# One inference step of a hybrid decoder layer: the halo's products in one tile with the first group's, a constant tile's products on TensorE in the first attention, and a new table of the work's order

## The chip, the cores and the metric

The kernel runs on all 8 cores of one Trainium2 chip. Every core does the same program on its own eighth of the positions; no core waits for another. The metric is the device time of one execution in microseconds, that of the slowest core. TensorE (PE) does the products, VectorE (DVE), ScalarE (ACT) and GpSimd (POOL) the rest; SyncE (SP), ScalarE and POOL issue the DMAs, each through a queue of its own.

## The reference

A layer for 16,384 prompt positions and 128 sample sequences of 8 positions, with 1024 features, in float32:

```python
h = rmsnorm(x, g_pre_mix)
q, k, v, u = split(h @ w_in)              # 512, 128, 128, 512 columns
q, k = rope(q, pos), rope(k, pos)
attn = sink_attention(q, k_all, v_all, window_mask, sinks)   # 8 heads of 64, 2 kv heads, window 128
pooled = pool_mix(u_ext, pos, pool_w, pool_scale)            # trailing means over 2, 4, 8, 16, less the token
mix = concat(rmsnorm(attn), rmsnorm(pooled)) @ w_out
x = x + rmsnorm(mix, g_post_mix)
ff = square(relu(rmsnorm(x, g_pre_mlp) @ w_up)) @ w_down     # 4096 hidden
x = x + rmsnorm(ff, g_post_mlp)
x = x + sigmoid(x @ w_ple_gate + b_ple_gate) * (p @ w_ple)
return x and the last keys, values and pooling inputs
```

Attention and pooling look back over the 127 and 15 positions before a position; for a sample sequence these come from given states.

## The kernel before

**Tiling.** A core has 2048 prompt positions in 16 tiles of 128, a halo tile (the 128 positions before its own, of which it needs k, v and the last 16 columns of u), and one sample tile (16 sequences of 8). They are worked in six groups, `GT`: tiles 1, 2 and the sample tile; then three tiles each, the last with two. A group has 384 columns (the last 256). Activations lie with features on partitions and positions along the free dimension, so a product has a 128x128 piece of a bf16 weight as the fixed operand and streams 384 columns; eight of them over the features make one output of 128 features in one PSUM bank.

**Weights.** w_in stays on chip in 11 pieces (`wi`), cast to bf16 by DMAs of POOL's queue at the start. All other weights pass through a ring of 1 MB slots (`ring0` to `ring2`; for the first group also `ring_ff` and `ring_x2`, which lie on space that is used later). At the first use a POOL DMA casts them, and SP writes them to a scratch in HBM; later uses are fetched by SP.

**Order.** The work is a list of steps (kind, group, index). `families()` (line 55) says how many steps each kind has, the table `PLAN` (74) gives each kind and part of a group a start and a step, and `order()` (196) sorts all by start + step x index. All engines walk this one list `ORDER`; each issues the instructions of its own kinds and waits by semaphores for what they need. So the table sets only the order on each engine; the start values are no times. SP and POOL issue their DMAs at places in the same list.

**The kinds of a group g**, in the order of the data: `xs` squares of x on ACT (L894) and their adds on DVE or POOL (`add_sq`, L610), `xm` the product with a tile of ones that sums them over partitions (L620), `xr` the reciprocal root on ACT (L883, L886), `h` (DVE, L1223). `q`, `k` (PE, L646), `u` (L677), `v` (L686); `qr`, `kr` the rotary of q and k on DVE (L1239 multiplies from PSUM, L1251 adds), `ue`, `ve` the evictions. `qk` the scores of an attention step (L732; sample L708, L716), `ex` their exponentials (ACT, L985, L987), `mk` the masks (POOL), `pv` the denominators and values (L759, L782; sample L769, L773), `pd` to `pa` their division and squares. `pool` the window sums (DVE), `pmm` their product (L798), `pe` its eviction and squares (L1008, L894). `cmP`, `cmA` the statistics of the two halves of mix and `cpr`, `car` their roots, `ct` the normalized halves, `out` the mixer's product (L820), `oe`. `m2`, `mr`, `m3` the residual of the mixer (DVE L1329, POOL L1437), `m4`, `m5`, `hr`, `m6` the next norm (`m6` L1335). `up` (L840), `re` relu on ACT (L1042, into one of three buffers `hr0` to `hr2`) and its square on DVE (L1349), `down` (L855), `fe` the eviction and squares, `dm`, `fr`, `x3` the second residual, `xb`, `gate`, `tn` the gated last term. `cm` are four copies from memory to memory of states, issued by POOL.

**The start.** DVE begins with `tv` (L1134 to L1146), the seven operations that make angles from the positions that a DMA brings, then the adds of `xs` of group 0; `hs`, `hm`, `hx`, `hh` make the halo's h in a tile `hH` of its own (L1189 to L1195), ahead of group 0's `h`. `tbs`, `tbc`, `tab` finish the rotary tables (ACT's sine; DVE L1149 to L1180). On PE the halo has two steps between q and k of group 0, `hk` (L658) and `hv`:

```python
for c in range(4):                      # u's last 16 columns
    for k in range(8):
        e.matmul(ps[:, 1, 128 + 16 * c:144 + 16 * c], lhsT=wi[:, 6 + c, k, :], rhs=hH[:, k, 112:128], ...)
for k in range(8):
    last = e.matmul(ps[:, 1, 0:128], lhsT=hH[:, k, :], rhs=wi[:, 10, k, :], ...)
```

(L666, L670); `hkr` turns the halo's k and `hve` evicts v and u.

## Time and profile before

| | |
|---|---|
| median of 3 runs (lowest to highest) | 933.32 us (930.62 to 939.85) |
| the profiled execution, its own time | 931.6 us |
| its span on the slowest core, core 0 | 930.0 us |
| spans of the eight cores | 921.4 to 930.0 us |
| mean granted clock of the cores | 0.943 to 0.952 |
| PE, DVE, ACT, POOL busy | 87%, 48%, 44%, 43% of the span |

All times below are of core 0, from the span's start. A row of the timeline has the begin of an instruction (or of several in one row), its duration, the engine and line, the operation with out<-in and the tile's sizes, the count, and in brackets how long the engine was idle before it and what released it. PE rows in which the clock is low show it by the duration of one product. The granted clock of a window is a share of 2.4 GHz.

### The profile page before, as it was taken

To read this page: it belongs to the slowest core of one execution; us is meant where nothing else is said; L and a number is where in the kernel's file an instruction comes from. 1 tells how busy PE (TensorE), PEld (TensorE's weight loads), DVE (VectorE), ACT (ScalarE), POOL (GpSimd) and SP (SyncE) were. 2 spreads that over 40 slices of the span, in tenths; PEclk is the share of its full clock that TensorE was granted. 3 is DMA by queue.
4 is the path that set the end of the run, shared out by engine and by line. 5 is a ranking of instruction groups with operands and counts; after the bars stand their busy time and mean duration, and the time that the engine had idled before them with its cause. 6 is when DMAs were issued, how large, how long until landed. Compare 5 with 4: busy or idle time off the path is not lost.

```text
span 930.0 us, 17459 instructions; the slowest of 8 cores (921.4 to 930.0 us)
## 1 busy us (share of the span) xinstructions
PE 809.8 (87%) x5184; PEld 475.1 (51%) x5184; DVE 448.5 (48%) x900; ACT 404.9 (44%) x852; POOL 395.8 (43%) x464
## 2 busy tenths in 40 slices
PE   0855947699689999999899999879999899999984
PEld 0432522355335555655456555445665556668753
DVE  3793695378941173672444673462482334024121
ACT  3146335443444365235646245634343644224332
POOL 4044376243533665214677014682323632311355
PEclk9875875999889999999999999999999999999999
DMA  8999569889978868623586424574526485568994
GB/s 171 197 220 225 104 101 113 234 144 215 219 187 163 252 224 265 215 78 136 174 272 224 156 91 142 203 231 165 199 76 205 159 256 207 195 211 286 285 228 179
DMA packets 28330, 176.81 MB, mean 190 GB/s; under 512 B 4528, under 2 KB 5808, under 8 KB 9904
## 3 DMA queue, kind: packets, MB, share of 16 engines
q1 hardware_dynamic: 20656, 139.63, 45.2%
q0 software_dynamic: 7296, 35.98, 23.1%
q8 instruction: 47, 0.77, 0.3%
q14 instruction: 43, 0.35, 0.1%
q10 hardware_dynamic: 288, 0.08, 0.1%
HBM read 176.00 MB, written 32.90 MB: 225 GB/s over the span
## 4 chain that ended last, share of the span: by engine, by line
PE 70%; DVE 8%; DMA 6%; POOL 5%; issue 5%; ACT 4%; ACTq 0%; POOLq 0%; DVEq 0%; SPq 0%
PE ps L855 25%; PE ps L840 23%; PE ps L646 5%; PE ps L866 3%; POOL accP L610 3%; PE ps L820 3%; PE ps L620 3%; PE ps L677 3%; DMA ring<-scr_gate 2%; PE ps L732 2%; DMA xbuf<-xin 2%; DVE h1T L1349 1%; DVE mixb L1329 1%; DMA th<-pos 1%; DVE ff L1354 1%
## 5 line engine op out<-in xcount | busy, mean ns | idle before, releaser
L855 PE MATMUL ps<-h1T,ring 128*128 128x384 bf16 (+1 forms) x1536 | 250.7, 320 | 3.0 <-ACT sq L894 1.9
L840 PE MATMUL ps<-rot,ring 128*128 128x384 bf16 (+1 forms) x1440 | 226.2, 319 | 10.3 <-ACT hr L1042 10.3
L855 PEld LDWEIGHTS ps<-h1T,ring 128*128 128x128 bf16 x1536 | 148.4, 98 | 100.8 <-issue 20.1
L840 PEld LDWEIGHTS ps<-rot,ring 128*128 128x128 bf16 x1440 | 141.3, 98 | 93.7 <-issue 15.6
L1349 DVE TENSOR_TENSOR h1T<-hr 128x384 bf16<-128x384 bf16 (+1 forms) x192 | 95.3, 508 | 133.1 <-ACT hr L1042 131.7
L1042 ACT ACTIVATE hr<-ps 128x384 bf16<-128x384 f32 (+1 forms) x192 | 89.1, 471 | 111.9 <-PE ps L840 74.8
L610 POOL TENSOR_TENSOR accP<-accP,sq 128x384 f32<-128x384 f32 (+1 forms) x102 | 100.4, 984 | 57.4 <-ACT sq L894 44.4
L610 POOL TENSOR_TENSOR accB<-accB,sq 128x384 f32<-128x384 f32 (+1 forms) x42 | 40.7, 970 | 141.7 <-ACT sq L894 141.0
L866 PE MATMUL ps<-rot,ring 128*128 128x384 bf16 (+1 forms) x384 | 67.3, 317 | 4.8 <-DMA ring<-scr_gate 2.1
L1424 POOL TENSOR_SCALAR_AFFINE_SELECT PT<-PT 128x512 bf16<-128x512 bf16 x32 | 24.9, 780 | 95.8 <-ACT PT L987 58.0
L820 PE MATMUL ps<-catT,ring 128*128 128x384 bf16 (+1 forms) x352 | 60.1, 327 | 4.2 <-DVE catT L1323 1.7
L1360 DVE SCALAR_TENSOR_TENSOR th<-th,ps 128x384 f32<-128x384 f32 (+1 forms) x48 | 25.5, 532 | 76.8 <-ACT th L1072 76.8
L1437 POOL TENSOR_TENSOR xbuf<-xbuf,mixb 128x384 f32<-128x384 f32 (+1 forms) x48 | 45.4, 982 | 29.4 <-DVE mixb L1329 29.4
L610 POOL TENSOR_TENSOR accX<-accX,sq 128x384 f32<-128x384 f32 (+1 forms) x35 | 33.9, 968 | 55.4 <-ACT sq L894 52.2
L646 PE MATMUL ps<-rot,wi 128*128 128x384 bf16 (+1 forms) x288 | 52.0, 336 | 4.9 <-DVE rot L1223 4.5
L1441 POOL TENSOR_TENSOR ff<-ff,xbuf 128x384 f32<-128x384 f32 x40 | 39.3, 1014 | 34.7 <-DVE ff L1354 34.7
L1335 DVE SCALAR_TENSOR_TENSOR rot<-xbuf,gcol,RA 128x384 bf16<-128x384 f32 (+1 forms) x48 | 34.9, 795 | 38.5 <-ACT RA L886 38.5
L866 PEld LDWEIGHTS ps<-rot,ring 128*128 128x128 bf16 x384 | 36.4, 97 | 30.5 <-issue 10.2
L987 ACT ACTIVATE PT<-ps 128x512 bf16<-128x512 f32 (+1 forms) x42 | 33.6, 801 | 41.3 <-PE ps L732 34.0
L894 ACT ACTIVATE sq<-ps 128x384 f32<-128x384 f32 (+1 forms) x102 | 48.3, 474 | 6.6 <-POOL accB L610 3.5
L820 PEld LDWEIGHTS ps<-catT,ring 128*128 128x128 bf16 x352 | 34.8, 100 | 29.5 <-issue 11.4
L894 ACT ACTIVATE sq<-xbuf 128x384 f32<-128x384 f32 (+1 forms) x84 | 40.2, 499 | 13.9 <-DVE accX L610 6.7
(182 smaller groups left out, 962.7 us busy)
## 6 DMA issues: line engine op xcount, KB each, us to landing
ring<-scr_dn SPq DMA_DIRECT2D x42, 1024.0 KB, 6.1
ring<-scr_up SPq DMA_DIRECT2D x40, 1024.0 KB, 6.5
ring<-scr_gate SPq DMA_DIRECT2D x12, 1024.0 KB, 5.9
ring<-scr_out SPq DMA_DIRECT2D x9, 1024.0 KB, 5.9
y<-ff POOLq DMA_DIRECT2D x20, 384.0 KB, 5.9
xbuf<-xin SPq DMA_DIRECT2D x4, 1536.0 KB, 12.4
ring<-w_down POOLq DMA_DIRECT2D x6, 1024.0 KB, 12.8
scr_dn<-ring SPq DMA_DIRECT2D x6, 1024.0 KB, 8.6
```

Of the source, the lines that this page charges most:

```text
L610: e.tensor_tensor(out=a[:, 0:n], in0=a[:, 0:n], in1=sq_of(ev)[:, 0:n], op=ALU.add).then_inc(s_acc.sem, 1)
L646: last = e.matmul(ps[:, pair + ab, 0:N], lhsT=wi[:, a + ab, k, :], rhs=rot_of(g, N)[:, k, :], start=(k == 0), stop=(k == 7))
L820: last = e.matmul(ps[:, 3 + i % 4, 0:M], lhsT=buf[:, (i % 4) * 1024 + k * 128:(i % 4) * 1024 + k * 128 + 128], rhs=v8(catT, M)[:, k, :], s ...
L840: last = e.matmul(ps[:, mlp_bank((kind, g, i)), 0:M], lhsT=buf[:, k * 512 + (i % 4) * 128:k * 512 + (i % 4) * 128 + 128], rhs=rot_of(g, M) ...
L855: last = e.matmul(ps[:, bank, 0:M], lhsT=buf[:, k * 128:(k + 1) * 128], rhs=h1T[:, k, 0:M], start=(k == 0), stop=(k == 31))
L866: last = e.matmul(ps[:, mlp_bank(("gate", g, i)), 0:M], lhsT=buf[:, (i % 4) * 1024 + k * 128:(i % 4) * 1024 + k * 128 + 128], rhs=rot_of(g ...
L894: e.activation(out=sq_of(ev)[:, 0:n], in_=src, func=AF.Square).then_inc(s_sq.sem, 1)
L1042: e.activation(out=hr[n % 3][:, 0:M], in_=ps[:, mlp_bank(("up", g, i)), 0:M], func=AF.Relu).then_inc(s_relu.sem, 1)
L1335: e.scalar_tensor_tensor(out=rot_of(g, M)[:, i, :], in0=x_all(g)[:, i, :], scalar=gcol[:, 8 + i:9 + i], in1=RA[:, 0:M], op0=ALU.mult, op1= ...
L1349: e.tensor_tensor(out=h1T[:, i, 0:M], in0=h, in1=h, op=ALU.mult).then_inc(s_h1.sem, 1)
L1437: e.tensor_tensor(out=v, in0=v, in1=v8(mixb, M)[:, i, :], op=ALU.add).then_inc(s_x2.sem, 1)
L1441: e.tensor_tensor(out=v, in0=v, in1=x_all(g)[:, i, :], op=ALU.add).then_inc(s_x3.sem, 1)
```

## The change

Four things are changed.

1. The halo's h and group 0's h lie side by side in one tile `h0` of 128 x 8 x 512 (columns 0 to 127 the halo). k of group 0 takes all 512 columns at once, u the last 400 (16 of the halo's), v all four tiles. The steps `hk`, `hv` and `hve` go. `hkr` waits for k; the evictions of u and v take the halo's columns along. Two scratch tiles of the pooling move, and `ring_ff` begins 4 KB later.
2. The seven operations `tv` are issued behind the last operation of group 0's h instead of at the head of DVE; with that the halo's h (`hh`) comes behind group 0's.
3. A new kind `wk`: 39 steps of 8 products of a constant 128x128 tile `wake` with itself, into a part of bank 0 that nothing reads. They wait for nothing but the engine's order, and stand between qk0.6 and out0.0 (first attention).
4. All numbers of the table are new, so that the order changes in all groups.

```diff
-    out += [(kind, 0, 1) for kind in ("hs", "hm", "hx", "hh", "hk", "hkr", "hv", "hve")]
-    out += [(kind, 0, 1) for kind in ("tv", "esk", "pwp", "wpl", "wpp", "so", "old", "tbs", "tbc")]
+    out += [(kind, 0, 1) for kind in ("hs", "hm", "hx", "hh", "hkr")]
+    out += [(kind, 0, 1) for kind in ("esk", "pwp", "wpl", "wpp", "so", "old", "tbs", "tbc")]
+    out += [("wk", 0, 38), ("wk", 1, 1)]
...
-    ("tab", 0, 0): (-24.54, 0.0), ("xm", 0, 0): (-2.98, 0.0), ("xr", 0, 0): (-124.31, 0.0), ("v", 0, 0): (201.82, 0.0),
...
+    ("tbs", 0, 0): (91.84, 0.0), ("tbc", 0, 0): (95.1, 0.0), ("wk", 0, 0): (763.59, 0.0), ("wk", 0, 1): (763.8, 0.0),
...
-    o_hb = o_ff + 8192
...
-    hH = at("hH", [128, 8, 128], BF16, o_hb)
...
+    h0 = at("h0", [128, 8, 512], BF16, o_ff - 16 * W)
...
+    wake = at("wake", [128, 128], BF16)
...
+                            if kind == "k" and g == 0:
+                                e.wait_ge(s_hh.sem, s_hh.at[k])
+                                last = e.matmul(ps[:, pair + ab, :], lhsT=wi[:, a + ab, k, :], rhs=h0[:, k, :],
+                                                start=(k == 0), stop=(k == 7))
...
                     if g == 0:
                         e.wait_ge(d_wi[6 + i].sem, 16)
+                        if i >= 2:
+                            e.wait_ge(s_hkr.sem, s_hkr.at[3])
                     for k in range(8):
-                        last = e.matmul(ps[:, UBANK[i], 0:N], lhsT=wi[:, 6 + i, k, :], rhs=rot_of(g, N)[:, k, :],
-                                        start=(k == 0), stop=(k == 7))
+                        last = e.matmul(ps[:, UBANK[i], 0:400 if g == 0 else N], lhsT=wi[:, 6 + i, k, :],
+                                        rhs=h0[:, k, 112:512] if g == 0 else h_of(g)[:, k, :], start=(k == 0), stop=(k == 7))
...
+                elif kind == "wk":
+                    for _ in range(8):
+                        e.matmul(ps[:, 0, 384:512], lhsT=wake[:], rhs=wake[:], start=True, stop=True)
...
                 elif kind == "hkr":
-                    e.wait_ge(s_hk.sem, s_hk.last)
+                    e.wait_ge(s_qp.sem, s_qp.at["k", 0, 0])
...
+                    if (g, i) == (0, 7):
+                        e.wait_ge(d_c["pos"].sem, 16)
+                        e.wait_ge(d_c["invf"].sem, 16)
+                        e.tensor_scalar(out=A, in0=A, scalar1=invf_t[:, 0:1], scalar2=None, op0=ALU.mult).then_inc(s_tabv.sem, 1)
...
+            e.memset(wake[:], 0.5).then_inc(s_init.sem, 1)
```

PE in group 0's projections: q (L646, in after L670), the halo's steps, k, u and v. In before the rows are

```order
L646 MATMUL ps<-rot_46,wi 128x384 x32
L658 MATMUL ps<-hH,wi 128x128 x16
L666 MATMUL ps<-hH,wi 128x16 x32
L670 MATMUL ps<-wi,hH 128x128 x8
L646 MATMUL ps<-rot_46,wi 128x384 x16
L677 MATMUL ps<-rot_46,wi 128x384 x32
L686 MATMUL ps<-wi,rot_46 128x128 x24
```

and in after

```order
L670 MATMUL ps<-h_77,wi 128x384 x32
L667 MATMUL ps<-h_77,wi 128x512 x16
L684 MATMUL ps<-h_77,wi 128x400 x32
L694 MATMUL ps<-wi,h_77 128x128 x32
```

so the three rows of `hH` are gone, and k, u and v stream 512, 400 and 128 columns of `h0`.

PE in the first attention, from the last score steps to the first denominators (`qT` x `ksT` sample scores, `rT` x `pw` the pooling's product, `accP` its statistics). In before

```order
L708 MATMUL ps<-qT,kT_66 128x2x128 x4
L716 MATMUL ps<-qT,ksT 128x2x8 x64
L708 MATMUL ps<-qT,kT_66 128x2x128 x4
L716 MATMUL ps<-qT,ksT 128x2x8 x64
L798 MATMUL ps<-rT,pw 128x384 x4
L620 MATMUL ps<-accP,ones_f 128x384
L759 MATMUL ps<-PT_57,ones_b 64x512 x2
L759 MATMUL ps<-PT_56,ones_b 64x512 x2
```

and in after, with the constant products between them,

```order
L716 MATMUL ps<-qT,kT_66 128x2x128 x4
L724 MATMUL ps<-qT,ksT 128x2x8 x64
L834 MATMUL ps<-wake 128x128 x24
L716 MATMUL ps<-qT,kT_66 128x2x128 x4
L724 MATMUL ps<-qT,ksT 128x2x8 x64
L806 MATMUL ps<-rT,pw 128x384 x2
L834 MATMUL ps<-wake 128x128 x32
L806 MATMUL ps<-rT,pw 128x384
L834 MATMUL ps<-wake 128x128 x8
L806 MATMUL ps<-rT,pw 128x384
L834 MATMUL ps<-wake 128x128 x80
L639 MATMUL ps<-accP,ones_f 128x384
```

Behind these rows another 8, 56 and 32 stand ahead of the three steps of denominators, 16, 32 and 24 ahead of the next two statistics and the mixer's product.

DVE at the second residual of the mixer, m31 (`mixb`), in the rotary of group 2's k (`rt`, `kT0`). In before

```order
L1251 TENSOR_TENSOR qT_65<-rt2_62,rt3_63 128x384
L1239 TENSOR_TENSOR rt0_60<-ps,cosT_70 128x384
L1239 TENSOR_TENSOR rt1_61<-ps,sinT_71 128x384
L1239 TENSOR_TENSOR rt2_62<-ps,cosT_70 128x384
L1239 TENSOR_TENSOR rt3_63<-ps,sinT_71 128x384
L1251 TENSOR_TENSOR kT0_66<-rt0_60,rt1_61 128x384
L1251 TENSOR_TENSOR kT0_66<-rt2_62,rt3_63 128x384
L1349 TENSOR_TENSOR h1T_50<-hr1_107 128x384
L1349 TENSOR_TENSOR h1T_50<-hr2_108 128x384
L1329 SCALAR_TENSOR_TENSOR mixb_59<-mixb_59,gcol_123,ps 128x384 x8
L1349 TENSOR_TENSOR h1T_50<-hr0_106 128x384
```

and in after

```order
L1262 TENSOR_TENSOR qT_65<-rt2_62,rt3_63 128x384
L1338 SCALAR_TENSOR_TENSOR mixb_59<-mixb_59,gcol_124,ps 128x384 x8
L1250 TENSOR_TENSOR rt0_60<-ps,cosT_70 128x384
L1250 TENSOR_TENSOR rt1_61<-ps,sinT_71 128x384
L1250 TENSOR_TENSOR rt2_62<-ps,cosT_70 128x384
L1250 TENSOR_TENSOR rt3_63<-ps,sinT_71 128x384
L1262 TENSOR_TENSOR kT0_66<-rt0_60,rt1_61 128x384
L1262 TENSOR_TENSOR kT0_66<-rt2_62,rt3_63 128x384
L1101 TENSOR_TENSOR sA_72<-ubuf_84 128x399
L1285 SCALAR_TENSOR_TENSOR rT_85<-sA_72,ubuf_84 128x384
L1288 COPY ubuf_84<-ubuf_84 128x16
L1358 TENSOR_TENSOR h1T_50<-hr1_105 128x384
```

so m31 has moved from behind kr2 and two squares of re0 (`h1T`) to ahead of kr2, and the window sums (`sA`) of group 2 come ahead of those squares. Of the other moves the prediction speaks of these: on PE v1 (24 products) stands between u1.0 and u1.1 to u1.3, not behind them; on ACT fe0.6 and fe0.7 stand behind all eight squares m42, not among the first three; on DVE m34 stands behind the square re3.15, not ahead of re3.0; on POOL the four copies `cm` stand ahead of m30's additions, not among m40's; the squares m41 begin behind re0.21 instead of re0.25.

## Rows read from the trace of the kernel before

**Rows 1.** The page, part 1: busy us, share of the span, instructions.

```profile
PE 809.8 (87%) x5184; PEld 475.1 (51%) x5184; DVE 448.5 (48%) x900; ACT 404.9 (44%) x852; POOL 395.8 (43%) x464
```

**Rows 2.** Windows: length; PE, PEld, DVE, ACT, POOL busy; PEclk; DMA share; GB/s.

```profile
46.00:48.00 2.00, 2.00 (x14) 1.22 (x13) 1.69 (x4) 0.47 (x2) 0.00 (x0) 1.00 1.03 185
56.00:58.00 2.00, 0.87 (x4) 0.16 (x4) 1.86 (x4) 0.98 (x1) 0.89 (x2) 0.52 1.02 250
200.00:250.00 50.00, 43.37 (x266) 24.86 (x263) 41.83 (x65) 19.19 (x45) 24.07 (x26) 0.97 1.00 211
250.00:300.00 50.00, 42.44 (x240) 21.03 (x240) 19.56 (x27) 22.47 (x42) 19.40 (x25) 0.90 0.77 185
300.00:400.00 100.00, 97.36 (x589) 57.72 (x588) 49.14 (x96) 42.19 (x88) 48.17 (x51) 1.00 0.73 232
```

**Rows 3.** The timeline of the start, DVE and PE.

```profile
11.67 0.29 DVE L1134 TENSOR_SCALAR th<-th,invf_t 128x146 f32<-128x146 f32 x1 [11.67 <-DMA th<-pos]
...
14.29 0.53 DVE L610 TENSOR_TENSOR accX<-accX,sq 128x384 f32<-128x384 f32 x1
...
19.47 1.62 PE L620 MATMUL ps<-accX,ones_f 128*128 128x384 f32 x2 [19.47 <-DVE accX L610]
...
23.68 1.66 DVE L1195 SCALAR_TENSOR_TENSOR hH<-xH,gcol,RXH 128x128 bf16<-128x128 f32 x6
25.26 4.31 DVE L1223 SCALAR_TENSOR_TENSOR rot<-xbuf,gcol,RX 128x384 bf16<-128x384 f32 x8
```

**Rows 4.** DMA issues of the first 13 us, median us to landing.

```profile
xbuf<-xin SPq DMA_DIRECT2D x2, 768.0 KB, 7.7
```

**Rows 5.** The timeline of PE and of VectorE in the first group's projections.

```profile
34.98 1.06 PE L658 MATMUL ps<-hH,wi 128*128 128x128 bf16 x16
...
40.16 1.01 PE L670 MATMUL ps<-wi,hH 128*128 128x128 bf16 x8
40.97 5.17 PE L646 MATMUL ps<-rot,wi 128*128 128x384 bf16 x16
45.97 5.36 PE L677 MATMUL ps<-rot,wi 128*128 128x384 bf16 x32
51.17 1.50 PE L686 MATMUL ps<-wi,rot 128*128 128x128 bf16 x24
...
35.80 0.56 DVE L1239 TENSOR_TENSOR rt<-ps,cosT 128x384 f32<-128x384 f32 x1
```

**Rows 6.** The timeline of PE in the first attention and the mixer's product.

```profile
65.25 0.61 PE L708 MATMUL ps<-qT,kT 32*128 32x256 bf16 x4 [1.38 <-ACT PT_x L987]
...
74.61 1.62 PE L620 MATMUL ps<-accP,ones_f 128*128 128x384 f32 x2 [3.00 <-POOL accP L610]
...
90.94 1.62 PE L620 MATMUL ps<-asum,ones_f 128*128 128x384 f32 x2 [1.84 <-ACT RX L886]
...
94.72 13.04 PE L820 MATMUL ps<-catT,ring 128*128 128x384 bf16 x60 [0.88 <-DVE catT L1323]
...
112.79 0.81 PE L620 MATMUL ps<-accP,ones_f 128*128 128x384 f32 x2
```

**Rows 7.** The timeline, 120 to 245 us, PE, POOL and VectorE.

```profile
122.49 5.28 PE L677 MATMUL ps<-rot,wi 128*128 128x384 bf16 x16 [3.69 <-DVE rt L1239]
...
219.90 7.65 POOL L1437 TENSOR_TENSOR xbuf<-xbuf,mixb 128x384 f32<-128x384 f32 x8
220.12 8.18 DVE L1349 TENSOR_TENSOR h1T<-hr 128x384 bf16<-128x384 bf16 x3
...
228.50 4.06 PE L840 MATMUL ps<-rot,ring 128*128 128x384 bf16 x24 [1.95 <-ACT hr L1042]
...
243.41 1.22 PE L620 MATMUL ps<-accP,ones_f 128*128 128x384 f32 x2 [3.02 <-POOL accP L610]
```

**Rows 8.** VectorE's squares of re in the page's part 5, and PE in up3.

```profile
L1349 DVE TENSOR_TENSOR h1T<-hr 128x384 bf16<-128x384 bf16 (+1 forms) x192 | 95.3, 508 | 133.1 <-ACT hr L1042 131.7
...
626.68 7.56 PE L840 MATMUL ps<-rot,ring 128*128 128x384 bf16 x37 [5.37 <-ACT hr L1042]
```

201 lines of the change are left out of this document (88 added, 113 removed), and 160 rows, old and new, of the table PLAN.

## Prediction

> **What bounds the kernel now.** I read the page first. TensorE is busy for 809.8 of 930.0 us [rows 1]. The windows say where the rest is: from 300 to 400 us PE is busy for 97.36 of 100 us at clock 1.00, so nothing is to be had there; from 200 to 300 us it is idle for 6.6 + 7.6 us; and in the first 100 us it waits and is slow at once [rows 2]. The two short windows show what goes before the clock's two levels: at 46 to 48 us, after PE had been without a gap, 1.00 (2.4 GHz); at 56 to 58 us, where PE works 0.87 of 2 us between ScalarE's exponentials, 0.52 (about 1.2 GHz). Then I followed the start in the timeline. VectorE's first instruction waits until 11.67 us for the DMA of the positions; only behind the table's seven operations do the seven adds of the x statistics run, from 14.29 us, and PE's first product comes at 19.47 us [rows 3]. Last I read PE in the first group's projections and attention [rows 5, 6], and the waits that follow [rows 7, 8].
>
> The profiled execution took 931.6 us (span 930.0), the median of three runs is 933.3. The sum is made against 931.6; I give the forecast 1 us more, half way to the median's level. About 1% (9.3 us) is what a measurement of this kernel can tell from no change.
>
> **The start.** Without the table ahead of them the adds are held only by x. Its two halves take a median 7.7 us from issue to landing [rows 4]; they are SP's first issues, and I put the landing of the second, later than the median, at some 11 us and the last add four pitches of 0.74 us later ((19.47 − 14.29)/7), at about 14.4. PE's 19.47 thus becomes 14.4 (bounds: 12.8, adds from the first half on without a pause; 19.5, if x is later than I think). h followed 19.47 by 5.8 us, of which 2.2 were the halo's eight operations (6 in 1.66 us) [rows 3] that now stand behind it, and by an estimate 0.6 the wait for the halo's root: h from 17.4 to 21.7. But then come the table's seven (11.67 to 14.29: 2.6), the halo's eight (2.2), and the rest of the table, 6.2 us in before from the end of h (29.57) to the first rotary operation at 35.80 [rows 3, 5]: 32.8. So 5 us of the 8 that h wins are given back, and 3.0 remain. The product q no longer sets anything: it ends near 27.
>
> **The halo's merge.** It removes PE's stretch from 34.98 to 40.97, 6.0 us: 16 + 32 + 8 products [rows 5]. The merged k waits until the rotary of the first q pair has read its bank (four operations of up to 0.56 us): 35.0. PE has then idled for 8 us, so I take its 16 products of 512 columns cold: 5.17/16 = 0.323 us for 384 columns gives 0.43, and 6.9 us; k ends at 41.9 instead of 46.1. u is 32 x 5.36/32 x 400/384 = 5.6 us if the clock is back, v 32 x 1.50/24 = 2.0. The first attention product starts behind v, at 49.5 instead of 52.6: **−3.1** (0 if u too is cold; −6 if the clock never falls).
>
> **The constant products.** No trace here shows them. The nearest rows are 24 products of 128 columns in 1.50 us (0.0625 us, full clock) and 8 in 1.01 us (0.126, half clock) [rows 5]; so 312 are 19.5 or 39.3 us of PE. What they can lie in is PE's idle time: 1.38 us before the last score step, 3.00 us before the statistics at 74.61, 1.84 us before those at 90.94 [rows 6]. The 24 between the last two score steps are at low clock, 3.0 us in a gap of 1.4: +1.5. The 80 before the statistics product start when the last pooled product is done, near 69, and end near 73.8; the chain of ScalarE and POOL that they wait for, 2.5 us earlier than before by an estimate (k's −4.2, less 1.5 for the 24), is ready at 72.1. The statistics come at 73.5 instead of 74.61. Behind it 8 + 56 + 32 cost more than the gaps they fill (−1 + 2 us), the warm statistics are 0.81 instead of 1.62 us [rows 6], and the sixteen, thirty-two and twenty-four in front of the mixer's product fill waits for ScalarE and VectorE. out0 begins at 92.3 instead of 94.72 with the full clock. Its 60 products took 13.04 us, 0.217 each, while 0.1675 is the full-clock price (5.36/32); part of the stretch was warm already. I take 11.2. End of out0: **−4.1**, the front's −3.1 included.
>
> **The new order up to 203 us.** PE waits 3.69 us for VectorE in the middle of u1 and then runs 16 products cold in 5.28 us, where they cost 2.7 at full clock [rows 7]. v1 (24 products, 1.5 us) now stands between u1.0 and the rest, which fills part of the wait and may keep the clock up. Against it, the four memory-to-memory casts go into POOL's queue ahead of the first residual additions, and x2's load is issued later. I take **−2** (bounds +2 and −5).
>
> **From 203 to 324 us.** Two waits stand alone here: 1.95 us at 228.50 for ScalarE's hr, and 3.02 us at 243.41 for POOL's sums [rows 7]. The first comes of VectorE: its three h1T products stand 8.18 us beside POOL's eight additions. Now the mixer's eight operations m31 stand ahead of kr2, whose four multiplications read PSUM, so POOL's additions run beside those and h1T comes behind. m4's squares are issued four steps earlier, which takes the second wait. Both are 5.0; the same shift moves out the pooling products of group 2 and the third group's h, and 3 of the 9 us that stay idle in these windows: **−8** (bounds −3, since only the two waits have a row, and −11).
>
> In the same place the Trainium skill speaks against the change: the page "SBUF — State Buffer", section "Who interferes with whom", says that VectorE's operations with two SBUF inputs and GpSimd's share a pair of ports as an exclusive lock, and that the loser blocks fully. The trace agrees: 2.7 us for one h1T beside the additions [rows 7], against 0.51 on the mean of all [rows 8]. By the row alone kr2 would hide m31; by the rule kr2's last two additions and the pooling sums, with two SBUF inputs, block as h1T did.
>
> **Later.** In ScalarE's order two evictions fe0.6 and fe0.7 now stand behind six squares m42, each paced by a POOL addition of 0.96 us (7.65/8) [rows 7], and PE's statistics for the first residual wait for them: at most 6 x 0.96 = 5.7, at least 0, since PE has products in hand; I take **+2.7**. In up3, m34 moves from ahead of re3's products to behind the sixteenth; PE's 5.37 us wait at 626.68 [rows 8] shrinks to some 2: **−3** (0 to −5). The remaining 500 us at 97% stay.
>
> Sum: −4.1 − 2 − 8 + 2.7 − 3 = −14.4; 931.6 − 14.4 + 0.8 = **918**.
>
> **Rivals.** *The constant products stay at half clock.* They cost 39.3 instead of 19.5 us, nearly all of the difference on the path, since the gaps are full already; out0 is no longer warm from its start (+1.8). −14.4 + 19.8 + 1.8 = +7.2: **939**, slower. For it: the clock falls in the attention where PE works half of the time [rows 2]. Against it: eighty in a row follow forty, and it was back at 46 us after a stretch without gaps. It decides at the 80 before the statistics: over 7 us there is this case.
>
> *The reorder gives nothing.* The DMA share is 1.00 from 200 to 250 us [rows 2]; if weights set the pace, the new order only moves the waits, and the two later terms nearly cancel: −4.1 − 2 gives **926**. For it: the casts of w_down and the x loads stand in that stretch. Against it: the waits of PE there name ScalarE and POOL, not a DMA.
>
> *The lock moves with the additions.* By the shared ports, as a mechanism of this kernel: m31 beside kr2 blocks its two additions and the pooling sums for 3 us, and m34 in the middle of re3 blocks h1T there as before. The 1.95 and the 3 are not won: −14.4 + 5 gives **923**.
>
> *The merge is hidden altogether*, as its price lies in the shadow of the table: the 3.0 of the start remain, and 919 results; I count it in the forecast's range.
>
> **How the numbers follow.** The forecast has 0.50 (911 to 922), the lock 0.14, the reorder for nothing 0.23, the half-clock products 0.13. Faster by over 1% means below 924: nine tenths of the forecast, half of the lock's case, a third of the one for nothing: 0.60. Slower by over 1% (above 942.6) needs the half-clock case at its worst: 0.07. Within 1%: 0.33. Eight in ten lie between 907 (all lower bounds that go together) and 936.
>
> **What would show it.** In the profile after: PE's first product near 14.4 us; h from 17.4; the first attention product near 49.5; the 80 constant products in about 5 us at clock 1.00 and not 10; out0's end near 103.5; no wait over 1.5 us at 225 and 240 us; a new wait of some 3 us near 328; the wait in up3 under 3. The prediction is wrong if the window from 60 to 92 us still shows clock 0.50, or if PE is still idle for 14 us between 200 and 300.

## The result, and the profile after

| | us |
|---|---|
| before, median of 18 runs (lowest to highest) | 932.01 (929.85 to 1015.86) |
| after, median of 18 runs | 927.94 (925.92 to 1025.16) |
| ratio after / before, 95% interval | 0.9957 (0.9945 to 0.9968) |
| predicted | 918 (907 to 936) |

The change makes the kernel faster by 0.43%, 4 us, where 14.4 were forecast: the sign was right, the size not. In some executions of several of these kernels a few cores show a granted clock of 0.81 for some 160 us; the ratios leave these out, except that no_wk's is made of such executions alone and merge_wk's has one among its four, and where too few others are left for a ratio (lean_wk, wk_early, wk_late) the others are given one by one and stages are read on the other cores.

The profiled execution of after took 925.92 us (span 924.4 on core 2). The page's part 1, busy us, share of the span and instructions:

```profile
PE 819.9 (89%) x5447; PEld 489.8 (53%) x5448; DVE 440.8 (48%) x900; ACT 407.8 (44%) x851; POOL 395.4 (43%) x465
```

TensorE is busy 10.1 us longer than in [rows 1] in a span 5.6 us shorter. Windows, first one of before (columns as in [rows 2]),

```profile
60.00:92.00 32.00, 15.89 (x206) 7.39 (x205) 16.55 (x33) 18.04 (x36) 18.05 (x20) 0.50 0.98 239
```

then of after:

```profile
60.00:92.00 32.00, 25.91 (x455) 22.06 (x454) 8.11 (x19) 15.93 (x33) 16.30 (x18) 0.86 1.00 236
...
200.00:250.00 50.00, 46.48 (x278) 26.23 (x276) 40.45 (x74) 21.26 (x48) 27.78 (x29) 0.93 0.97 209
250.00:300.00 50.00, 40.22 (x228) 20.52 (x227) 11.17 (x20) 23.26 (x44) 18.20 (x23) 0.91 0.80 193
```

From 60 to 92 us the clock is 0.86 instead of 0.50 and PE is busy for 25.91 us instead of 15.89: the constant products fill waits and bring the full clock back for most of the stretch. From 200 to 300 us PE idles for 3.5 + 9.8 = 13.3 us, against 14.2 in [rows 2]: the gain sought there is nearly absent, and the second half is worse than before.

The start, timeline of after, DVE and PE, which answers to [rows 3, 5]:

```profile
12.48 0.56 DVE L629 TENSOR_TENSOR accX<-accX,sq 128x384 f32<-128x384 f32 x1 [0.93 <-ACT sq L905]
...
14.68 0.56 DVE L629 TENSOR_TENSOR accX<-accX,sq 128x384 f32<-128x384 f32 x1 [0.17 <-DVE accX L629]
...
18.52 4.33 DVE L1217 SCALAR_TENSOR_TENSOR h<-xbuf,gcol,RX 128x384 bf16<-128x384 f32 x8 [1.64 <-ACT RX L897]
...
15.49 1.62 PE L639 MATMUL ps<-accX,ones_f 128*128 128x384 f32 x2 [15.49 <-DVE accX L629]
...
36.45 6.12 PE L667 MATMUL ps<-h,wi 128*128 128x512 bf16 x15 [8.52 <-DVE qT L1262]
...
46.25 2.87 PE L684 MATMUL ps<-h,wi 128*128 128x400 bf16 x16 [0.97 <-DVE rt L1250]
...
50.83 0.39 PE L740 MATMUL ps<-qT,kT 32*128 32x256 bf16 x4
```

The adds pause before 12.48 for the squares of x's second half, the first product comes at 15.49 (forecast 14.4), h runs from 18.52 to 22.85 (17.4 to 21.7), and k starts at 36.45 (35.0). Then u waits 0.97 us for the rotary of k, which was not in the sum. The first attention product comes at 50.83 (49.5).

PE in the first attention, timeline of after (L724 are sample scores, L834 the constant products, L806 the pooled products, L639 the statistics, L828 the mixer's product), which answers to [rows 6]:

```profile
62.36 2.74 PE L834 MATMUL ps<-wake 128*128 128x128 bf16 x24
...
67.40 0.21 PE L724 MATMUL ps<-qT,ksT 32*128 32x16 bf16 x4 [1.06 <-issue]
...
68.25 3.04 PE L834 MATMUL ps<-wake 128*128 128x128 bf16 x32
...
71.41 1.03 PE L834 MATMUL ps<-wake 128*128 128x128 bf16 x8
72.26 0.34 PE L806 MATMUL ps<-rT,pw 128*128 128x384 bf16 x1
72.43 4.63 PE L834 MATMUL ps<-wake 128*128 128x128 bf16 x80
76.90 0.86 PE L639 MATMUL ps<-accP,ones_f 128*128 128x384 f32 x2
...
96.34 0.81 PE L828 MATMUL ps<-catT,ring 128*128 128x384 bf16 x4
...
98.91 9.49 PE L828 MATMUL ps<-catT,ring 128*128 128x384 bf16 x57 [0.21 <-DVE catT L1332]
```

The 24 cost what was said (2.74 us at half clock; 3.0 forecast), the 80 too (4.63; 5). But behind the 24 PE stands for 1.06 us in the middle of the last score step, where before has no wait, and the profile names nothing that it waited for ("issue"). And the 80 begin at 72.43, not near 69: 32 and 8 constant products stand between the pooled products and take 3.04 + 1.03 us. The statistics start at 76.90 (73.5), the mixer's product at 96.34 (92.3), and it ends at 108.40 (103.5).

PE and POOL around out2, timeline of after (L629 POOL's adds of squares, L1390 its issue of a piece of w_down), which answers to the last of [rows 7]:

```profile
288.21 0.53 POOL L1390 DMA_DIRECT2D ring<-w_down  x1 [4.58 <-PE ps L828]
...
289.71 1.00 POOL L629 TENSOR_TENSOR accP<-accP,sq 128x384 f32<-128x384 f32 x1
...
296.90 0.99 POOL L629 TENSOR_TENSOR accP<-accP,sq 128x384 f32<-128x384 f32 x1 [0.20 <-POOL accP L629]
...
282.30 10.56 PE L828 MATMUL ps<-catT,ring 128*128 128x384 bf16 x64
298.14 1.62 PE L639 MATMUL ps<-accP,ones_f 128*128 128x384 f32 x2 [5.28 <-POOL accP L629]
```

Of the two waits of [rows 7] that the prediction's term for 203 to 324 us counted, the one for hr is still 1.62 us (at 234.82) and the one for POOL's sums is gone (the statistics at 238.72 wait for nothing), but a new one of 5.28 us stands behind out2: its 64 products now run in one piece, the statistics are next on PE, and POOL starts their seven adds, 1.2 us apart, only when it has issued a piece of w_down, for whose ring slot it stood 4.58 us behind out2's own products.

In up3 the wait of 5.37 us [rows 8] is gone; the timeline of PE in after has all its 256 products in one row:

```profile
612.30 41.76 PE L851 MATMUL ps<-rot,ring 128*128 128x384 bf16 x256
```

**The steps beside the forecast.** The table has the change from before at the ends of the forecast's steps, from the first product of each stage on PE (the out0 row: the last), as the median over the eight cores of the profiled executions; a row is the difference of two such points. no_wk_b is after without any constant product. How far one execution can be trusted here, two kernels tell whose order is that of before up to up3 (m34_only and m34_xs5 below): they differ from before by −0.3 us in the first row, by −1.7 and −0.5 in the second and by −0.2 and +0.3 in the third.

| step | forecast | after | no_wk_b |
|---|---|---|---|
| to the end of out0 | −4.1 | +1.3 | −2.6 |
| to q2 (about 200 us) | −2 | −0.2 | −0.6 |
| to up1 (about 320) | −8 | −2.1 | −3.9 |
| to gate0 (about 343) | +2.7 | +0.8 | +0.7 |
| to up3 (about 611) | 0 | +0.5 | +1.4 |
| up3 | −3 | −7.8 | −7.8 |
| behind up3 | 0 | +2.6 | +2.8 |
| end | −14.4 | −4.9 | −10.0 |

### The profile page after: what moved, and what is told of

Read it like the earlier page. It is cut to its first block, busy times and chain, and to the rows that moved or that the text cites. A ratio compares the mean times of both kernels' runs of the same rounds, so it can differ in the third digit from the quotient of the medians.

```text
span 924.4 us, 17947 instructions; the slowest of 8 cores (917.2 to 924.4 us)
## 1 busy us (share of the span) xinstructions
PE 819.9 (89%) x5447; PEld 489.8 (53%) x5448; DVE 440.8 (48%) x900; ACT 407.8 (44%) x851; POOL 395.4 (43%) x465
## 4 chain that ended last, share of the span: by engine, by line
PE 76%; DVE 7%; issue 5%; DMA 4%; POOL 4%; ACT 4%; DVEq 0%; POOLq 0%; ACTq 0%; SPq 0%
PE ps L866 26%; PE ps L851 24%; PE ps L828 5%; PE ps L670 3%; PE ps L877 3%; PE ps L639 3%; PE ps L684 3%; DMA ring<-scr_gate 2%; POOL accP L629 2%; PE ps L834 2%; PE ps L740 2%; DMA xbuf<-xin 1%; PE ps L767 1%; DMA ring<-scr_dn 1%; PE ps L790 1%
## 5 line engine op out<-in xcount | busy, mean ns | idle before, releaser
L1358 DVE TENSOR_TENSOR h1T<-hr 128x384 bf16<-128x384 bf16 (+1 forms) x192 | 83.8, 449 | 163.1 <-ACT hr L1052 162.4
L1052 ACT ACTIVATE hr<-ps 128x384 bf16<-128x384 f32 (+1 forms) x192 | 89.8, 472 | 111.5 <-PE ps L851 77.8
L629 POOL TENSOR_TENSOR accP<-accP,sq 128x384 f32<-128x384 f32 (+1 forms) x102 | 99.6, 976 | 67.1 <-ACT sq L905 53.5
L629 POOL TENSOR_TENSOR accB<-accB,sq 128x384 f32<-128x384 f32 (+1 forms) x42 | 41.2, 982 | 196.5 <-ACT sq L905 195.4
L828 PE MATMUL ps<-catT,ring 128*128 128x384 bf16 (+1 forms) x352 | 57.4, 322 | 0.9 <-DVE catT L1332 0.8
L1451 POOL TENSOR_TENSOR ff<-ff,xbuf 128x384 f32<-128x384 f32 x40 | 39.1, 1012 | 42.9 <-DVE ff L1363 42.9
L629 POOL TENSOR_TENSOR accX<-accX,sq 128x384 f32<-128x384 f32 (+1 forms) x35 | 33.3, 952 | 40.2 <-ACT sq L905 37.5
L1300 DVE TENSOR_TENSOR dsum<-ps,esk 128x512 f32<-128x512 f32 x17 | 11.7, 691 | 78.3 <-PE ps L767 61.9
L828 PEld LDWEIGHTS ps<-catT,ring 128*128 128x128 bf16 x352 | 34.7, 99 | 23.5 <-issue 4.9
L1082 ACT ACTIVATE th<-ps,bh 128x384 f32<-128x384 f32 (+1 forms) x48 | 26.6, 562 | 40.5 <-PE ps L877 25.1
L1457 POOL TENSOR_TENSOR ff<-ff,th 128x384 f32<-128x384 f32 x40 | 39.4, 1001 | 11.0 <-DVE th L1369 10.7
```

Source lines behind the costliest of these rows:

```text
L629: e.tensor_tensor(out=a[:, 0:n], in0=a[:, 0:n], in1=sq_of(ev)[:, 0:n], op=ALU.add).then_inc(s_acc.sem, 1)
L828: last = e.matmul(ps[:, 3 + i % 4, 0:M], lhsT=buf[:, (i % 4) * 1024 + k * 128:(i % 4) * 1024 + k * 128 + 128], rhs=v8(catT, M)[:, k, :], s ...
L1052: e.activation(out=hr[n % 3][:, 0:M], in_=ps[:, mlp_bank(("up", g, i)), 0:M], func=AF.Relu).then_inc(s_relu.sem, 1)
L1358: e.tensor_tensor(out=h1T[:, i, 0:M], in0=h, in1=h, op=ALU.mult).then_inc(s_h1.sem, 1)
L1451: e.tensor_tensor(out=v, in0=v, in1=x_all(g)[:, i, :], op=ALU.add).then_inc(s_x3.sem, 1)
L1457: e.tensor_tensor(out=v, in0=v, in1=t, op=ALU.add).then_inc(s_y.sem, 1)
```

## The experiments

All are edits of the list `ORDER`, behind its making. `put(steps, behind)` takes steps out of the list and puts them behind another step. Unless said otherwise a kernel computes the same as before; the constant products feed nothing. Ratios are to the kernel before on the same chip. "B:" marks the kernel before as the base, "A:" after.

### Which part pays: products, merge, up3

**no_wk**: the changed kernel without the constant products.

```diff
 A:
-ORDER = order()
+ORDER = [p for p in order() if p[0] != "wk"]
```

> The changed kernel without its 312 constant products; all else as in the change. Theory A (they stand on the path: 24 cold ones before the last score step, 80 that end 1.6 us after POOL's sums are ready, 56 and 32 ahead of denominators whose banks are free earlier; together some 9 us of delay against 3 us won in the warm mixer's product and 2 to 3 in warm attention products): the first group's mixer product starts at about 91 us instead of 96, runs cold in 15 us, and q of the second group starts at about 106 instead of 108; the time is 0 to 3 us shorter than the changed kernel's 928. Rival B (the clock is worth more than the delay): q of the second group starts at 111 or later and the time is 3 us or more above the changed kernel's.

1.0173 (1.0153 to 1.0193), a number that says nothing of the constant products, as each of these executions has cores at 0.81 from 298 us on. Up to there its stages can be read: out0 starts at 89.8 us (after 96.2), q1 at 104.2 (108.1). The ratio without the 0.81 is that of no_wk_b below.

**merge_only**: the code of after with the table of before and no constant products; the halo's h behind h, its rotary ahead of k's.

```diff
 A, with PLAN of before and without the family "wk":
+put([("hh", 0, 0)], ("h", 0, 7))
+put([("hkr", 0, 0)], ("qr", 0, 1))
```

> The changed kernel's code with the table of the kernel before and without the constant products: the merged halo, the angles behind the first group's h, and the halo's rotary ahead of k's. Theory A (what the merge wins at the start is real but small, and only the new table and the constant products lose it again): the first product on TensorE at 15.5 us, the first score step at 50.6 or earlier (52.6 in the kernel before), the second group's q 2 us earlier than in the kernel before, and the time 1 to 3 us shorter. Rival B (the attention behind it waits for ScalarE and POOL as before, and the gain is hidden): q of the second group at the same time, no change.

0.9998 (0.9987 to 1.0009). q1 starts 2.1 us earlier than in before and the profiled execution ends 2.1 us earlier; in the measured time nothing is left that can be told.

**merge_wk**: merge_only with the 312 products at the places they have in after.

> The merged kernel with the table of before, plus the 312 constant products at the places among TensorE's steps that the changed kernel has them at. Theory A (on the path they cost more than the clock gives back): the second group's q starts 3 to 4 us later than in the merged kernel without them (104.8), and the time is 2 to 4 us longer than that kernel's 930.2. Rival B (the clock is worth it): q not later than 104.8 and the time shorter.

1.0083 (1.0050 to 1.0115): 0.85 percentage points above merge_only. One of the four executions behind it, 942.51 us, has two cores at 0.81 for a part of the time; the other three took 935.34 to 939.28. out0 starts at 99.4 instead of 91.0 us, q1 at 111.5 instead of 104.8.

**m34_only**: before with one move of the new order, m34 behind re3.15.

```diff
 B:
+put([("m3", 4, i) for i in range(8)], ("re", 3, 15))
```

> The kernel before with one move: the second step of the mixer's residual of group 4 (eight operations on VectorE and eight additions on POOL) comes behind the sixteenth square of re3 instead of ahead of the first. Theory A (the whole gain that is left in the changed kernel comes from this one place, where its up3 ends 7.5 us earlier relative to its start): up3 to be 7 us shorter than in the kernel before and the time 5 to 7 us shorter, ratio about 0.994. Rival B (the gain belongs to the new table as a whole, or the wait comes back at the other end of up3): less than 2 us.

0.9990 (0.9965 to 1.0016): nothing in the time; up3 is 1.1 us shorter. Timeline of m34_only in up3, POOL and PE (L1446 POOL's residual additions, L619 its adds of squares, L849 up):

```profile
633.26 8.04 POOL L1446 TENSOR_TENSOR xbuf<-xbuf,mixb 128x384 f32<-128x384 f32 x8 [18.01 <-DVE mixb L1338]
641.25 0.72 POOL L619 TENSOR_TENSOR accX<-accX,sq 128x256 f32<-128x256 f32 x1
...
643.12 15.83 PE L849 MATMUL ps<-rot,ring 128*128 128x384 bf16 x80 [3.84 <-ACT hr L1051]
```

The wait of 5.37 us [rows 8] has become one of 3.84 us 16 us later: POOL's eight additions now stand in front of the adds of group 5's squares, the squares on ACT wait for those adds, and relu for up3 stands behind the squares. **m34_xs5** moves these squares (xs5) and m44 out of the way too, as after's table does:

```diff
 B:
 put([("m3", 4, i) for i in range(8)], ("re", 3, 15))
+for i in range(8):
+    put([("xs", 5, i)], ("re", 3, 21 + i))
+put([("m4", 4, i) for i in range(8)], ("xr", 5, 0))
```

> The kernel before with m34 behind the sixteenth square of re3, as in the run with that move alone, and with the eight squares xs5 on ScalarE six steps of re3 later and the squares m44 behind the last of re3, as the changed kernel has them. Theory A (the move alone only handed the wait on: POOL's eight additions m34 then stand in front of the additions of xs5, ScalarE's squares xs5 wait for their buffers, and hr waits behind them; both moves together take the wait away): up3 without a wait over 1 us, 7 us shorter than in the kernel before, and the time 5 to 7 us shorter. Rival B (the gain needs more of the new table): up3 still waits 3 us or more.

0.9930 (0.9917 to 0.9944): up3 is 7.7 us shorter and ends 8.1 us earlier, and the profiled execution ends 7.5 us earlier. Three small moves in the kernel before are worth more than the whole change.

### What holds out2

**out2_mixed** interleaves out2 with five steps of down0 again, as before has it.

```diff
 A:
+seq = [("out", 2, i) for i in range(4)]
+for i in range(4):
+    seq += [("down", 0, 16 + i), ("out", 2, 4 + i)]
+put(seq + [("down", 0, 20), ("m2", 2, 0)], ("down", 0, 15))
```

> The changed kernel with out2 and down0.16 to down0.20 interleaved as in the kernel before, so that the statistics product of out2 stands behind down0.20 and not right behind out2.7. Theory A (the gain of 6 us that the new order has at the start of out2 is given back in a 5.3 us wait of that product for POOL's sums): the wait goes, up1 starts at about 315 us instead of 320.5, and the time is about 5 us shorter than the changed kernel's 928. Rival B (weights or POOL's later additions hold down0's end anyway): up1 starts within 1 us of 320.5 and the time is the same.

0.9976 (0.9959 to 0.9994). PE's wait for POOL falls from 5.28 to 1.05 us, but on core 0 three new ones come: 2.26 us for w_down's DMA at 291, 0.61 for another piece of weights at 316, 1.44 for ScalarE in up1 (the one for w_down is from under 0.5 to 4.15 us on the eight cores). **out2_fe** adds the places of fe0.4, fe0.6 and fe0.7 in ScalarE's order:

```diff
 A, out2_mixed:
+put([("fe", 0, 6)], ("fe", 0, 5))
+put([("fe", 0, 7)], ("m4", 2, 2))
+put([("fe", 0, 4)], ("oe", 2, 7))
```

> The interleaved out2 of the second experiment of this kind, and on ScalarE fe0.4 ahead of the root of the mixer's statistics and fe0.6 and fe0.7 among the first three squares m42, as in the kernel before. Theory A (once the wait for POOL's sums is gone, fe0.6 and fe0.7 behind the squares hold the statistics of the second residual by 1.4 to 2 us): the wait at the second step of up1 goes, the gate of the first group starts at about 341.5 us instead of 344, and the time is 2 us below the interleaved kernel's. Rival B (weights of down0 that land late set this stretch): the wait of 2.3 us for w_down stays and the gate starts within 1 us of 344.

0.9977 (0.9946 to 1.0008), and again gate0 is not earlier (344.3 against 342.7 us). In its second run, out2_fe_b, PE's timeline reads (core 2; L882 down, L655 statistics):

```profile
289.04 2.72 PE L882 MATMUL ps<-h1T,ring 128*128 128x384 bf16 x8 [3.39 <-DMA ring<-w_down]
...
304.22 0.88 PE L655 MATMUL ps<-accP,ones_f 128*128 128x384 f32 x2 [1.05 <-POOL accP L645]
```

Ordered one way, PE waits for POOL's sums; ordered the other, for the weights that the same POOL issues. From out2's start to up1 before takes 35.0 us in the median of its cores, after 39.9, no_wk_b 39.2 (both in one piece), out2_mixed 37.4 and out2_fe_b 39.1: the time is longer with the new order in either form, so that the wait for POOL's sums alone does not account for it.

### Fewer constant products

**lean_wk** keeps 96 of the 312: 8 ahead of the last two pooled products, 40 behind them, 8 + 8 among the denominators, 16 + 16 around the last statistics.

```diff
 A:
-ORDER = order()
+LEAN = [3, 8, 9, 10, 11, 12, 19, 30, 32, 33, 36, 37]
+ORDER = [p for p in order() if p[0] != "wk" or (p[1] == 0 and p[2] in LEAN)]
```

> The changed kernel with 96 of its 312 constant products: 8 between the second and third pooled product, 40 before the first statistics, 8 before the second denominators, 8, 16 and 16 ahead of the next two statistics and the mixer's product; each stretch no longer than TensorE's wait at that place in the kernel without any. Theory A (only what exceeds the waits costs): the mixer's product starts at 90 us as in the kernel without them (96 in the changed one) and runs warm in 12 us, so the second group's q starts at 102 to 104, and the time is 3 to 6 us below the changed kernel's. Rival B (with so few the clock stays at half): q at 104 to 105, as with none. Rival C (each place has its own reason and the path is elsewhere): q at 107 or later.

No ratio; its one execution without the 0.81 took 920.05 us. q1 starts at 102.4 us, 5.7 earlier than in after.

The next three stood on one chip. **merge_m34** is merge_only with the moves of m34_xs5; **lean_out2** is lean_wk with the moves of out2_fe; **merge_m34_lean** is merge_m34 with 96 constant products at the places of lean_wk.

> The kernel before with the merged Halo (as in merge_only) and the move of the m34 sums, the xs5 squares and m44 (as in m34_xs5). If the two pieces lie in places that are both on the path, they add: the first group of out1 starts some 2 us earlier (as in merge_only), up3 ends some 10 us earlier, and the time is about 922 us, ratio 0.990. Rival: what the Halo wins is given back at the next wait behind it, as in merge_only (0.9998): then about 924.5 us, ratio 0.993, the same as m34_xs5.

> The changed kernel with 96 constant products instead of 312, out2 and down0.16 to 20 interleaved as in the kernel before, and fe0.4, fe0.6, fe0.7 placed as in out2_fe. Theory: the granted clock of 0.81 from 298 to 460 us on some pairs of cores in the runs with fewer products follows the wait of 5.3 us for POOL's sums at 282 to 298 us; with that wait cut to about 1 us the clock stays above 0.9 there and the time is about 919 us, ratio 0.987. Rival: the stretch of 0.81 comes with fewer products whatever the wait is: about 943 us, ratio 1.015.

> merge_m34 with 96 constant products (8, 40, 8, 8, 16, 16 at the places of lean_wk). If the lean products pay (they hold the clock before out0 and cost little on the path), the first group of q1 starts at about 102.5 us, 2 us ahead of merge_m34, and the time is about 919 us, ratio 0.987. Rival 1: the products cost as much on the path as they give: the same as merge_m34, about 922 us. Rival 2: a pair of cores runs at 0.81 from 298 us as in lean_wk: about 943 us.

merge_m34 0.9936 (0.9916 to 0.9955), the rival's value, although its profiled execution ends 10.7 us earlier than before; lean_out2 0.9898 (0.9858 to 0.9939); merge_m34_lean 0.9885 (0.9871 to 0.9900), q1 at 102.8 us.

**no_wk_out2** is lean_out2 without any constant product.

```diff
-ORDER = [p for p in order() if p[0] != "wk" or (p[1] == 0 and p[2] in LEAN)]
+ORDER = [p for p in order() if p[0] != "wk"]
```

> lean_out2 without its 96 constant products: no product of the constant tile at all, but out2 and down0.16 to 20 interleaved and fe0.4, fe0.6, fe0.7 placed as there. Theory: the stretch of 0.81 in no_wk follows the wait of 5.3 us for POOL's sums between out2 and up1; that wait is about 1 us here, so the clock stays above 0.9 on all cores, and the time is 2 us above lean_out2 (q1's first group at some 104 instead of 102.6 us), about 922 us, ratio 0.990 to 0.992. Rival: the 0.81 comes where the constant products are missing: about 943 us, ratio 1.015.

0.9896 (0.9872 to 0.9921), q1 at 104.6 us. So far the kernels with fewer than 312 constant products had run on one chip with out2 in one piece and on another with it interleaved, so that "the wait behind out2 brings the 0.81" was not told from "the chip does". The four that decide were run again on one chip.

> no_wk again (the changed kernel without constant products, out2 in one piece), beside no_wk_out2_b on the same chip. Theory: the stretch at 0.81 from about 298 to 460 us goes with the wait of 5.3 us for POOL's sums behind out2, whatever chip: about 944 us, ratio 1.015. Rival: it goes with the chip that no_wk ran on first: without it the time is about 920 us, ratio 0.989.

> no_wk_out2 again, beside no_wk_b. Theory (the wait of 5.3 us behind out2): about 921 us, ratio 0.990, no core at 0.81. Rival (the chip, or the missing products): the same time as no_wk_b, 920 or 944 us with it.

> lean_out2 again: 96 constant products, beside none (no_wk_out2_b) and 312 (out2_fe_b). If each constant product in front of out0 costs time on the path, the three lie in the order 0, 96, 312: about 921, 923 and 929 us. Rival: only those beyond 96 cost, as the lean ones lie in waits: 921, 920 and 929 us.

> out2_fe again: all 312 constant products, beside 96 and none on the same chip. Theory: they cost 7 to 8 us on the path in front of out0, which reach the end: about 929 us, ratio 0.998, 0.8 percentage points above no_wk_out2_b. Rival: the difference to no_wk_out2 was one of the chips: the two agree within 0.3%.

| kernel | constant products | out2 | ratio (95%) |
|---|---|---|---|
| out2_fe_b | 312 | interleaved | 0.9967 (0.9949 to 0.9985) |
| lean_out2_b | 96 | interleaved | 0.9880 (0.9860 to 0.9900) |
| no_wk_out2_b | 0 | interleaved | 0.9898 (0.9880 to 0.9917) |
| no_wk_b | 0 | one piece | 0.9898 (0.9867 to 0.9928) |

The wait behind out2 does not bring the 0.81 by itself: no_wk_b has that wait, and in its profiled execution a clock of 1.00 behind it. In two others of its six, which were not profiled, cores 4 and 5 end some 20 us later at a mean clock of 0.92, as cores of no_wk do; whether the wait plays a part stays open. Out2's form makes no difference to the time. The 312 products cost 0.7 points, 6.4 us; between 96 and none nothing is settled here (the intervals overlap; merge_m34_lean against merge_m34 was 0.5 points in their favour).

### Which of the 312

**wk_early** keeps the first 64 (24 and the 40 among the pooled products), **wk_late** the other 248.

```diff
 A, wk_early:
+ORDER = [p for p in order() if p[0] != "wk" or (p[1] == 0 and p[2] < 8)]
 A, wk_late:
+ORDER = [p for p in order() if p[0] != "wk" or p[1] == 1 or p[2] >= 8]
```

> The changed kernel with the first 64 constant products alone: 24 ahead of the last score step and 40 among the four pooling products, which the prediction's sum for the 80 left out. Theory: these 64 run at half clock on the path to POOL's sums and delay them, so that the statistics behind them start some 1.7 us later than without any (73.6 in no_wk_b) at about 75.3, out0 some 2 us later at 92, and the time is about 923 to 924 us, ratio 0.992. Rival: they lie in the wait for POOL's sums, the statistics start at 73.6 and the time is that of no_wk_b, 921 us, ratio 0.990.

> The changed kernel without those 64: the 80, 8, 56, 32, 16, 32 and 24 remain (248). Theory: the 80 start at about 69 and end, half of them or more at half clock, between 74 and 77; what the 64 cost is saved (out0 at 93 to 94 instead of 96.2), what the later ones cost stays (out0 at 90.0 without any), and the time is about 925 us, ratio 0.994. Rival: the cost is all of the 248 behind the pooling products: then out0 at 96, ratio 0.996 as the changed kernel.

Without ratios; executions without the 0.81 took 925.25 us (wk_early, one) and 920.63 and 922.33 (wk_late), where the kernel before took 929.05 to 933.67 on the same chip. Timelines of core 2, PE and POOL, first no_wk_b (L732 sample scores, L814 pooled products, L647 statistics; POOL's L1439 a mask of the last exponentials, L637 its adds of squares),

```profile
63.44 1.07 PE L732 MATMUL ps<-qT,ksT 32*128 32x16 bf16 x64
...
67.31 0.48 PE L814 MATMUL ps<-rT,pw 128*128 128x384 bf16 x1 [0.29 <-ACT catT L1026]
72.44 1.62 PE L647 MATMUL ps<-accP,ones_f 128*128 128x384 f32 x2 [4.65 <-POOL accP L637]
...
65.76 0.64 POOL L1439 TENSOR_SCALAR_AFFINE_SELECT PT_x<-PT_x 128x512 bf16<-128x512 bf16 x1
...
71.19 0.99 POOL L637 TENSOR_TENSOR accP<-accP,sq 128x384 f32<-128x384 f32 x1 [0.20 <-POOL accP L637]
```

then wk_early,

```profile
61.57 2.74 PE L842 MATMUL ps<-wake 128*128 128x128 bf16 x24
...
66.74 0.22 PE L732 MATMUL ps<-qT,ksT 32*128 32x16 bf16 x4 [1.11 <-issue]
...
71.21 0.33 PE L814 MATMUL ps<-rT,pw 128*128 128x384 bf16 x1
74.90 0.88 PE L647 MATMUL ps<-accP,ones_f 128*128 128x384 f32 x2 [3.37 <-POOL accP L637]
...
68.21 0.64 POOL L1439 TENSOR_SCALAR_AFFINE_SELECT PT_x<-PT_x 128x512 bf16<-128x512 bf16 x1 [2.61 <-ACT PT_x L1005]
...
73.66 0.99 POOL L637 TENSOR_TENSOR accP<-accP,sq 128x384 f32<-128x384 f32 x1 [0.20 <-POOL accP L637]
```

and wk_late:

```profile
67.90 6.37 PE L842 MATMUL ps<-wake 128*128 128x128 bf16 x80
74.11 0.86 PE L647 MATMUL ps<-accP,ones_f 128*128 128x384 f32 x2
...
93.59 0.81 PE L836 MATMUL ps<-catT,ring 128*128 128x384 bf16 x4
```

Medians, us, over the eight cores (of wk_late over the six without the 0.81):

| | none (no_wk_b) | first 64 | other 248 | all (after) | 96 (lean_out2_b) |
|---|---|---|---|---|---|
| last score step ends | 65.2 | 67.8 | 64.9 | 67.6 | 65.5 |
| last pooled product | 68.0 | 72.5 | 67.7 | 72.2 | 68.3 |
| POOL's sums end | 72.9 | 75.5 | 72.6 | 75.3 | 73.2 |
| statistics start | 73.1 | 75.8 | 74.3 | 76.8 | 73.4 |
| out0 starts | 90.0 | 92.6 | 93.9 | 96.2 | 90.2 |
| q1 starts | 104.2 | 107.0 | 105.8 | 108.1 | 102.5 |

With the first 64 everything from the last score step on is 2.6 us late: ScalarE's last exponentials, POOL's masks of them, POOL's sums, the statistics, out0. The delay is there in front of the pooled products, so it comes from the 24: of the rows of core 2, POOL's mask is 2.45 us later and its last add 2.47. The 40 push the last pooled product by 4.5 us, but POOL's adds stand behind its masks and do not wait longer for it. That a run with the 24 alone would show the same was not tried. The 80 start at 67.90 in wk_late and the statistics start 1.7 us behind POOL's sums, 1.2 us later than without; another 2.7 us of what the 248 cost at out0's start are lost behind the statistics.

The two parts add: +2.6 and +3.9 make 6.5 of the 6.2 us at out0's start. The full clock gives back 14.2 − 11.9 = 2.3 us in out0 itself (the difference of the last two rows), and some 4 us remain. The 96 leave out the 24 and all but 8 of the 40, and out0 starts as early as with none.

## Why the prediction was wrong

**The constant products**, the step that failed first. The forecast had them at −1.0 (the end of out0 at −4.1 with the front's −3.1); they cost +3.9 there (+1.3 against −2.6) and 0.7 points in the measured time. What the prediction said of them one by one was right: 24 in 2.74 us at half clock, 80 in about 5 us at full clock, out0's last 60 products in 11.1 us (11.2). The rival "half clock" did not come. Two terms were wrong, in medians of the table above and of before.

The chain of ScalarE and POOL that the 80 wait out was put at "2.5 us earlier than before", k's −4.2 less 1.5 for the 24. Without constant products POOL's sums end at 72.9 us instead of 74.6 in before, 1.7 earlier, as the last score step does (65.2 instead of 66.9): k's lead does not reach that far. And the 24 take 2.4 us of it instead of 1.5, with the time that PE stands idle behind them. So the chain is 0.7 us later than before. The 80 then end 1.5 us behind it, as forecast (1.4). The 40 among the pooled products, which stand in the rows of the order above and in no term of the sum, are why the 80 do not start "near 69"; the statistics do not show a cost of theirs.

Behind the statistics the forecast let the 8, 56, 32, 16, 32 and 24 cost −1 + 2 us, and with the warm statistics out0 was to come 1.3 us sooner behind them. From the statistics to out0's start pass 19.4 us in after and 16.9 in no_wk_b: +2.6, which takes up all of the 2.3 that the full clock gives back in out0. The sum also read out0's begin in the wrong row: at 94.72 the fifth of its products starts, and the first is this one of before, so that "92.3 instead of 94.72" was no gain in out0's start:

```profile
92.35 1.49 PE L820 MATMUL ps<-catT,ring 128*128 128x384 bf16 x4
```

**203 to 324 us**: −8 forecast, −2.1 measured. The forecast holds up to out2: there after is 5.9 us ahead of before and was 1.1 behind at q2, so 7.0 are won. Then 4.9 are given back before up1; in after PE stands for 5.28 us of that stretch and waits for POOL's sums. The sum had no wait behind out2, whose products had lost the down products between them. But the wait is not the whole cause: interleaved again, it is one for w_down, and 1.3 to 4.6 us are given back all the same (36.3 to 39.6 us from out2 to up1, against 35.0). From q2 to up1 −2.9 to −4.0 remain in the interleaved kernels with 312 or 96 constant products, −4.3 and −6.5 in the two executions of no_wk_out2, and −3.9 in no_wk_b with out2 in one piece; executions of one program differ by 1 to 2 us here. So the term was about half as large as forecast, and the rival "the reorder gives nothing" was nearer to the measured time, for a reason that it had only in part. What sets the stretch from out2 to up1 stays open; whether it is w_down's arrival was not tried by itself.

**The lock.** The Trainium skill's page "SBUF — State Buffer", section "Who interferes with whom", has VectorE's instructions with two SBUF inputs contend with those of GpSimd that read SBUF, by an exclusive lock. m31 beside kr2, timeline of after, POOL and DVE:

```profile
210.50 8.32 POOL L1447 TENSOR_TENSOR xbuf<-xbuf,mixb 128x384 f32<-128x384 f32 x8 [4.38 <-DVE mixb L1338]
...
206.01 1.02 DVE L1262 TENSOR_TENSOR qT<-rt,rt 128x384 bf16<-128x384 f32 x2
...
213.94 0.56 DVE L1250 TENSOR_TENSOR rt<-ps,cosT 128x384 f32<-128x384 f32 x1
...
215.79 2.18 DVE L1262 TENSOR_TENSOR kT<-rt,rt 128x384 bf16<-128x384 f32 x2
217.89 1.36 DVE L1101 TENSOR_TENSOR sA<-ubuf 128x399 f32<-128x399 f32 x1
```

Of the instructions beside POOL's additions those with two SBUF inputs take 1.09 us instead of 0.51, the ones that read PSUM 0.56 as ever; the trace agrees with the page on who is hit. It cost about 2 us of DVE (1.2 in kr2's two additions, 0.8 in the first window sum, which takes 0.57 us later on), and the rival that hung on it did not come: the wait for hr did not grow but shrank, from 1.95 to 1.62 us.

**The start**: −2.0 at the first attention product where −3.1 was forecast; the sum put the first product at 14.4, which is where it had the last add begin (its own 11 us and four pitches of 0.74 make 14.0); that add began at 14.68 and takes 0.56 us itself. u's wait of 0.97 us for the rotary of k was in no term.

**fe0.6 and fe0.7**: +2.7 forecast; this stretch lost 0.8, and no new wait stands near 328 us. **up3**: −3 forecast, −7.8 measured, beyond the bound of −5: the term was mis-sized, because the sum kept 2 us of the wait, and the whole wait went. m34's move, the only one that the sum named, is worth 1.1 of it (m34_only); the squares xs5 on ScalarE and m44, which the new table moves too, bring the rest (m34_xs5: 7.7). **Behind up3** 2.6 us are given back that the sum had at nothing, 1.7 of them in gate3 (17.1 us to the next product of up, 15.4 in before), where PE waits for ScalarE three times and has dropped to half clock when it goes on (0.35 us a product; timeline of after):

```profile
725.17 0.32 PE L877 MATMUL ps<-rot,ring 128*128 128x384 bf16 x1 [0.63 <-ACT rot L1072]
...
727.81 2.77 PE L877 MATMUL ps<-rot,ring 128*128 128x384 bf16 x8
```

That the time still lies between 907 and 936 is partly luck: up3 gave 4.8 us more than forecast, where the other steps together fell 14.3 short.

**Best.** lean_out2_b (0.9880) and merge_m34_lean (0.9885) are 1.2% below the kernel before and 0.7 to 0.8 points below the change; without constant products the change is 0.9898.

## What to carry to other kernels

Products that only keep the clock up must not stand ahead of a product that starts a chain over other engines: the 24 ahead of the last score step made that chain 2.4 us later, the 80 behind it cost 1.2, and all 312 cost more than the full clock gave back, where 96 at chosen places cost nothing that can be told. When a lead is carried through a sum, follow it to the product that the next wait hangs on: k was to be 4.2 us earlier, and the chain behind the scores was 1.7. When a wait is removed by a new order, look for the next one on the same engine: of the 7.0 us won ahead of out2, 4.9 were lost behind it, and both orders of out2 wait on one POOL queue that adds and issues weights. Move a step together with whoever shares its buffers: m34 alone brought nothing, with the squares behind it 0.7%.
